# A decoder trunk on eight cores: which DMA queue carries the nine pieces of x

**Trace summary.** How to read it: one execution, slowest core, us unless ns; L and a number is a source line. 1 busy time by engine, 2 the same in 40 slices (tenths; PEclk the granted TensorE clock), 3 DMA queues, 4 the chain that set the end, 5 groups by cost and what they waited for, 6 DMA issues and landing times.

```text
span 772.9 us, 8001 instructions; the slowest of 8 cores (766.4 to 772.9 us)
## 1 busy us (share of the span) xinstructions
PE 650.4 (84%) x3462; PEld 387.8 (50%) x3462; DVE 170.9 (22%) x257; ACT 149.0 (19%) x205; POOL 19.2 (2%) x46
## 2 busy tenths in 40 slices
PE   8899999999999999999989997666666666666666
PEld 6787877778988676868843331111111111112311
DVE  4675232332435241463510000000000000000001
ACT  4752422322224211543321000000000000000001
POOL 0102100000000000000000000000000000000000
PEclk9999999999999999999999999999999999999999
DMA  8999989328566997999999999999999999999994
GB/s 212 244 330 329 327 321 284 125 79 271 195 195 219 274 334 218 348 322 339 340 340 332 338 343 340 343 332 340 343 340 333 340 342 335 337 332 335 338 337 169
DMA packets 37474, 229.80 MB, mean 297 GB/s; under 512 B 4416, under 2 KB 6208, under 8 KB 11712
## 3 DMA queue, kind: packets, MB, share of 16 engines
q1 hardware_dynamic: 34704, 223.23, 86.9%
q10 hardware_dynamic: 2736, 6.07, 2.6%
HBM read 228.76 MB, written 0.52 MB: 297 GB/s over the span
## 4 chain that ended last, share of the span: by engine, by line
PE 52%; DMA 42%; SPq 4%; DVE 1%; ACT 1%; issue 0%; ACTq 0%; DVEq 0%
DMA slot_raw<-stream 42%; PE ps L880 11%; PE ps L882 10%; PE ps L881 10%; PE ps L1009 6%; PE ps L1028 6%; PE ps L1015 5%; SPq L399 2%; PE ps L899 1%; PE ps L886 1%; SPq L369 1%; PE ps L919 1%; SPq L378 0%; DVE slot L652 0%; PE ps L952 0%
## 5 line engine op out<-in xcount | busy, mean ns | idle before, releaser
L1028 PE MATMUL ps<-slot_raw,own 128*64 128x512 f32 x640 | 148.8, 600 | 59.5 <-DMA slot_raw<-stream 59.4
L880 PE MATMUL ps<-slot 128*128 128x512 f32 (+2 forms) x480 | 180.4, 376 | 4.5 <-DVE slot L648 3.9
L881 PE MATMUL ps<-slot 128*128 128x512 f32 (+2 forms) x480 | 170.7, 356 | 0.0
L882 PE MATMUL ps<-slot 128*128 128x512 f32 (+2 forms) x480 | 170.7, 356 | 0.0
L1028 PEld LDWEIGHTS ps<-slot_raw,own 128*64 128x64 f32 x640 | 41.8, 136 | 164.2 <-DMA slot_raw<-stream 88.6
L1009 PE MATMUL ps<-slot_raw,bias 128*64 128x512 f32 x352 | 85.9, 608 | 42.3 <-DMA slot_raw<-stream 42.3
L880 PEld LDWEIGHTS ps<-slot 128*128 128x128 f32 x480 | 90.8, 189 | 24.1 <-issue 6.1
L881 PEld LDWEIGHTS ps<-slot 128*128 128x128 f32 x480 | 91.0, 190 | 11.3 <-issue 1.0
L882 PEld LDWEIGHTS ps<-slot 128*128 128x128 f32 x480 | 90.9, 189 | 10.6
L652 DVE TENSOR_TENSOR slot<-slot_raw,slot 128x2048 fp32r<-128x2048 f32 x29 | 66.3, 2288 | 44.3 <-ACT slot L459 44.2
L864 DVE SCALAR_TENSOR_TENSOR pT<-ps,small,probs 128x512 f32<-128x512 f32 (+1 forms) x6 | 4.2, 707 | 322.9 <-PE ps L1028 273.1
(11 more groups left out here) (132 smaller groups left out, 286.0 us busy)
## 6 DMA issues: line engine op xcount, KB each, us to landing
slot_raw<-stream SPq DMA_DIRECT2D x199, 1024.0 KB, 32.5
slot_raw<-stream SPq DMA_DIRECT2D x16, 256.0 KB, 13.4
slot_raw<-x_keys SPq DMA_DIRECT2D x7, 512.0 KB, 12.7
slot_raw<-stream SPq DMA_DIRECT2D x6, 512.0 KB, 18.6
slot_raw<-rows ACTq DMA_DIRECT2D x2, 1024.0 KB, 12.1
slot_raw<-mem SPq DMA_DIRECT2D x4, 512.0 KB, 11.8
bias<-bias_table ACTq DMA_DIRECT2D x8, 192.0 KB, 3.9
bias<-bias_table ACTq DMA_DIRECT2D x4, 256.0 KB, 4.9
```

What stands on the lines that cost most here:

```text
L880: mm(dst, l_hi, r_hi, start=start, stop=False)
L881: mm(dst, l_hi, r_lo, start=False, stop=False)
L882: return mm(dst, l_lo, r_hi, start=False, stop=stop)
L1028: return mm(ps[half_of(t % 2), bank, :], own[:, k, :], ring(v)[:, quarter(t)], start=k == 0, stop=k == KT - 1)
```

**Old kernel.**

- time, median of 2 runs: 787.75 us (777.35 and 798.14)
- the profiled execution's own time: 774.87 us
- its span, slowest core (core 6): 772.9 us
- spans of the 8 cores: 766.4 to 772.9 us
- PE busy: 650.4 us (84%)
- ACT busy: 149.0 us (19%)
- DVE busy: 170.9 us (22%)
- DMA: 229.80 MB, mean 297 GB/s
- chain that ended last: PE 52%, DMA 42%, SyncE's issues 4%

**Task.**

```python
D_MODEL, SEQ, MEM_LEN, D_FF = 2048, 512, 256, 5632

def reference(x, mem, ...):
    h = x
    for l in range(DEPTH):          # DEPTH = 1
        a = rmsnorm(h, norm_mix[l])
        h = h + hybrid_mixer(a, w_in[l], ...)       # a @ w_in, attention, @ w_out
        mem_n = rmsnorm(mem, norm_mem[l])
        h = h + memory_cross_attn(rmsnorm(h, norm_xattn[l]), mem_n, wq_x[l], wk_x[l], wv_x[l], wo_x[l])
        h = h + swiglu(rmsnorm(h, norm_ffn[l]), w_gate[l], w_up[l], w_down[l])
    return rmsnorm(h, norm_final)
```

**Change tried.** SyncE no longer issues x. ScalarE issues piece 0 of x, then `gain`, then pieces 1 to 8, all ahead of anything else it does. The pieces, their destinations and their semaphores are the same. SyncE issues the weights in the same order as before.

```diff
-X_BEFORE = {(0, 0): 0, (0, 1): 1, (0, 2): 2, (1, 0): 3, (1, 2): 4, (2, 0): 5, (2, 2): 6, (3, 0): 7, (3, 2): 8}
...
                     for t in range(0, 4, count):
-                        if (u, t) in X_BEFORE:
-                            load_x(sp, X_BEFORE[u, t])
                         at = slice(t * WIDE, (t + count) * WIDE)
                         sp.dma_start(ring(u)[:, at], stream[u][:, at]).then_inc(quarter_sem(u, t), 16)
...
+            load_x(act, 0)
             act.dma_start(gain[:, :], gains).then_inc(gain_landed, 16)
+            for i in range(1, len(X_PIECES)):
+                load_x(act, i)
             act.wait_ge(consts_set, 1)
             nc.scalar.activation(spare, eps, ACT.Sqrt)
             act.wait_ge(gain_landed, 16)
```

**Predicted.** DMA was taken to set the end, with its schedule set by TensorE. A 5 us later start, less 2 us absorbed, plus about 1 us for a colder clock, on 777.35 us gave 781 us, range 773 to 795 us.

**Effect.** The kernel now needs 0.73% more time.

| | before | after |
|---|---|---|
| time, median of all runs | 785.0 us (774.91 to 799.31, 10 runs) | 782.21 us (778.86 to 783.47, 11 runs) |
| ratio | 1 | 1.0073 (95% interval 1.0053 to 1.0092) |
| spans of the 8 cores, profiled execution | 766.4 to 772.9 us | 769.9 to 778.4 us |
| PE busy, slowest core | 650.4 us | 654.5 us |

The change makes the kernel 0.7% slower: 781.6 us in the mean against the 776.0 us of the comparable runs of before, 5.6 us more.

What follows compares the result with a forecast made beforehand.

Steps and rivals of the forecast that it cites:

- the path: Whole kernel: DMA sets the end and TensorE sets DMA's schedule, so an early TensorE shift reaches the end one to one.
- the sign of its sum: Whole kernel: slower, from 3 us lost by the late start plus about 1 us for a colder clock.
- its number: Whole kernel: 781 us, range 773 to 795 us.
- only the first 50 us matter: TensorE's first 50 us: a shift there reaches the end one to one; nothing later changes.
- x and weights should land at about the same times as before: Early loads: both queues share DMA engines already busy 0.98 of 10 to 30 us, so landing times hardly move.
- The term of 5 us for ScalarE's start: ScalarE's start: issues lasting as on SyncE put its first copy near 10 us, 5 us later; first product near 14 us.
- The absorbed 2 us: TensorE up to 53 us: of 2.8 us idle in waits for weight or x pieces, a late start absorbs about 2.
- the estimate of 1 us for the colder clock: TensorE's start: about 1 us more lost to a colder clock after the longer gap behind the warm-up.
- two rival ways: Early ScalarE queue: quick issues, ending near 773 us, or half bandwidth, about 787 us.
- nine issues at 0.4 us each: ScalarE's queue: quick issues, two queues at 330 GB/s in place of 250, TensorE loses early waits; end near 773 us.
- The other one: ScalarE's queue: half bandwidth holds each issue longer, first copy at 15 us or later; about 787 us.

Runs made afterwards that it cites:

- The repeat: The kernel before, unchanged, run again on another chip: 773.38 us in the mean.

**Why the prediction was right about the path and the sign of its sum, and wrong in its number.**

- **That only the first 50 us matter was right.** The prediction said that a shift of TensorE there reaches the end one to one. On core 5 SyncE's first wait for a freed slot ended 5.65 us later, and at 316 us the distance was 5.68 us; the kernel lost 5.6 us (ratio 1.0073).
- **The main cause is that x on ScalarE's own queue makes TensorE's first stage start late, and feeds it weights late.** ScalarE is held by its nine issues of x (until 10.5 us on core 5), and its first copy of x goes from 4.87 to 11.81 us in the mean of the cores, TensorE's first product from 8.15 to 14.04 us. A late start alone is enough: with ScalarE made to wait until 13.0 us and the queues left as before, the kernel lost 4.9 us on cores 4 to 7. An early start alone is no cure: with the first copy at 7.12 us, but six of nine pieces of x on ScalarE's queue, the kernel lost 4.5 us (ratio 1.0055), and TensorE waited 4.51 us behind its first product; ScalarE waited 10.6 us for weights there, 1.2 us for x. The two overlap after the change: a TensorE that starts late waits little (0.88 us) for weights that come late.
- **How the loss divides between the two stays open.** With x on ScalarE's queue but its issues spread among its first copies the kernel lost 1.6 us (-0.5 to 3.7); with gain issued first as well, on another chip, it lost 2.8 us where the change lost 3.4, and ScalarE then waited mostly for pieces of x (5.9 us), which were issued late.
- **The step that failed is "x and weights should land at about the same times as before".** It was argued from DMA engines that are busy either way. But at 8 to 20 us the weights' queue moved 1.42 MB per core and x's 2.33 MB, in equal numbers of packets (771 and 770), and the eighth weight quarter was copied at 25.6 us, before at 22.5 us; ScalarE waited for it to land on all eight cores, before on none (on two in a second profile). With ScalarE started late and the queues as before it was copied at 23.1 us, and TensorE had no wait behind its first product, so the 0.88 us that it waited after the change can be read as what late data added to the sum. Gain landed later as well (8.4 us after its issue, before 4.1 us), but on another chip 8.1 against 6.7 us, so much of this is not the change.
- **The term of 5 us for ScalarE's start was too small.** It took SyncE's issue times over to ScalarE and put the first copy near 10 us and the first product 5 us later; measured were 11.81 us, 6.9 us later than before, and a first product 5.9 us later. Missed were, on core 5, the table load of 1.28 us behind the issues and one issue of 3.90 us where 2.31 us was the longest before. To move the table load ahead brought nothing (ratio 1.0052, against 1.0040 of the change on that chip), so its length is no part of the sum by itself.
- **The absorbed 2 us were right in size**: TensorE's waits behind its first product fell from 2.73 to 0.88 us. First product 5.9 us later, less 1.85 us, leaves 4.0 us of the 4.9 us by which ScalarE's copy of the first queries came later. The remaining 0.8 us fit the estimate of 1 us for the colder clock (0.66 at 10 to 20 us on core 5), but a longer warm-up that kept the clock full saved no time that the runs can show (it lost 4.7 us, 2.6 to 6.8). That the kernel lost 5.6 us and this mean 4.9 us is left open; the time is that of the slowest core.
- **The number was read off the wrong base.** The sum said 4 us slower and was put on the faster of two times, 777.35 us, which gave 781 us. The table of before gave 787.75 us as the median, so 781 us reads as a faster kernel, while the sum said slower. The prediction should have stated the ratio, 1.005, since the two times of before lay 21 us apart. Measured were 1.0073 here and 1.0040 on another chip. That the median, 782.21 us, lies so near 781 us is partly luck: 777.35 us lies 1.3 us above the mean of the comparable runs of before (776.0 us), which made up for most of the 1.6 us by which the sum was too small.
- **Neither of the two rival ways came up.** The kernel would have gained if ScalarE's queue had taken nine issues at 0.4 us each; the eight behind gain took 8.82 us on core 5. The other one needed a first copy at 15 us or later; it came at 12.6 us at the latest.

**What to carry to other kernels.**

One queue that interleaves two streams in the order in which they are used is a schedule; split over two queues the streams shared by packets here, and the one with larger packets ran ahead while the other came late. An engine that computes early shouldn't issue a burst ahead of its first work: one issue took 0.4 us here, another 3.9 us. When a late start and late data overlap, repairing one may show little, so test each alone against the kernel before, not only as a repair of the kernel after.

**What the runs showed of the hardware that was not expected.**

- Two queues shared by packets, not by bytes: 820 and 843 packets on core 5 at 8 to 20 us carried 2.28 and 1.55 MB. Both together moved 3.75 MB per core against 3.38 MB of one queue, on another chip 3.56 against 3.46 MB. The Trainium skill, "DMA: Bandwidth & Descriptors", section "Issuing engines are not separate DMA queues", says that starting DMAs from several engines saves only the time that the sequencer needs to start them. These runs agree in that the kernel became no faster, and ScalarE pays that time instead (8.82 us for eight issues on core 5).
- The first microseconds vary a lot in one and the same kernel. Gain of 40 KB landed 3.7 to 4.5 us after its issue in one profile of before and 4.7 to 7.5 us in another. The repeat put ScalarE's first copy 2.6 us later, and its copy of the first queries at 68.1 us in place of 66.5 us. In their first 8 us the DMA engines moved 1.33 MB per core in the one and 0.88 MB in the other, at nearly the same busy share (68.1 and 64.5%).
- The duration of an issue on ScalarE's queue isn't a property of the transfer: the same eight issues of x took 7.73 us on one core and 14.34 us on another in one execution.
